# Input by quarters, its turning inside the first projection unit, and a sliced first weight part

## The diff under test

The input x is loaded in four quarters instead of two halves; the other three quarters are asked for behind weight parts 0, 1 and 2. Part 0 comes in two DMAs and is split slice by slice, each slice with a signal of its own. TensorE does ten transposes of the identity whose result nobody reads, then turns the first quarter of x (turns 0 and 1) and begins with the products. Turns 2 to 7 stand inside the first unit, two for each of its parts 0, 1 and 2, ahead of that part's second and third slice. ScalarE and VectorE split turns 2 and 3 ahead of part 1, turns 4 and 5 ahead of part 2, and turns 6 and 7 behind part 2, ahead of part 3.

```diff
--- before.py
+++ after.py
@@ -193,7 +193,10 @@
         slot_no = reg_v[:, 4096:4352]
         slot_now = reg_v[:, 4352:4352 + BLOCK]
 
-        x_landed = [sem(f"x_landed{k}") for k in range(2)]
+        x_landed = [sem(f"x_landed{k}") for k in range(PARTS)]
+        first_landed = [sem(f"first_landed{k}") for k in range(2)]
+        first_hi = sem("first_hi")
+        first_split = sem("first_split")
         part_landed = [sem(f"part_landed{r}") for r in range(PLACES)]
         part_hi = sem("part_hi")
         part_split = sem("part_split")
@@ -329,6 +332,13 @@
 
             return ring[i % PLACES // 2][:, place_cols(i, False)]
 
+        def part_loads(i):
+
+            return i // PLACES + (1 if i % PLACES else 0)
+
+        def slice_of(part, c):
+            return part[:, c * 512:(c + 1) * 512]
+
         def lo_part(i):
             return ring_r[i % PLACES // 2][:, place_cols(i, False)]
 
@@ -437,11 +447,11 @@
 
         @block.sync
         def _(sp):
-            def x_half(half):
-                cols = slice(half * D // 2, (half + 1) * D // 2)
-                sp.dma_start(x_sb[:, :, cols], x_v[:, :, cols]).then_inc(x_landed[half], 16)
-
-            x_half(0)
+            def x_quarter(q):
+                cols = slice(q * D // PARTS, (q + 1) * D // PARTS)
+                sp.dma_start(x_sb[:, :, cols], x_v[:, :, cols]).then_inc(x_landed[q], 16)
+
+            x_quarter(0)
             for i in range(ALL_PARTS):
                 u, q = part_unit(i)
                 src = (win_v if i < IN_PARTS else wout_v)[:, q * PC:(q + 1) * PC, u * 512:(u + 1) * 512]
@@ -450,9 +460,15 @@
                     sp.dma_start(ext_dram.ap().rearrange("(a h) n -> h a n", a=2), ext_sb).then_inc(ext_stored, 16)
                 if i >= PLACES:
                     sp.wait_ge(part_read, i - PLACES + 1)
-                sp.dma_start(raw_part(i).rearrange("p (c n) -> p c n", n=512), src).then_inc(part_landed[i % PLACES], 16)
+                place = raw_part(i).rearrange("p (c n) -> p c n", n=512)
                 if i == 0:
-                    x_half(1)
+                    for j in range(2):
+                        these = slice(j * PC // 2, (j + 1) * PC // 2)
+                        sp.dma_start(place[:, these, :], src[:, these, :]).then_inc(first_landed[j], 16)
+                else:
+                    sp.dma_start(place, src).then_inc(part_landed[i % PLACES], 16)
+                if i < PARTS - 1:
+                    x_quarter(i + 1)
                 if i == 3 * PARTS:
                     sp.dma_start(sinks[:, :], sinks_b.broadcast_to([P, HEADS_A])).then_inc(consts_landed, 16)
                     sp.dma_start(gain_rows[0:8, :], gain_a[0].rearrange("(c p) -> c p", p=P)).then_inc(consts_landed, 16)
@@ -659,7 +675,7 @@
 
             def split_hi(i):
 
-                act.wait_ge(part_landed[i % PLACES], 16 * (i // PLACES + 1))
+                act.wait_ge(part_landed[i % PLACES], 16 * part_loads(i))
                 a.copy(hi_part(i), raw_part(i)).then_inc(part_hi, 1)
 
             def evacuate(k):
@@ -667,11 +683,20 @@
                 proj_out(k, 0, lambda o, i, s: a.activation(o, i, ACT.Copy, scale=s)).then_inc(proj_act, 1)
 
 
-            x_hi(range(KC // 4))
-            split_hi(0)
-            x_hi(range(KC // 4, KC // 2))
+            def first_slice_hi(c):
+                if c % (PC // 2) == 0:
+                    act.wait_ge(first_landed[c // (PC // 2)], 16)
+                a.copy(slice_of(hi_part(0), c), slice_of(raw_part(0), c)).then_inc(first_hi, 1)
+
+            x_hi([0])
+            first_slice_hi(0)
+            x_hi([1])
+            for c in range(1, PC):
+                first_slice_hi(c)
             for i in range(1, LEAD):
+                x_hi([2 * i, 2 * i + 1])
                 split_hi(i)
+            x_hi(range(2 * LEAD, KC // 2))
             act.wait_ge(ext_stored, 16)
 
             def swap_keys():
@@ -836,7 +861,7 @@
 
             def split_lo(i):
 
-                dve.wait_ge(part_hi, i + 1)
+                dve.wait_ge(part_hi, i)
                 v.tensor_tensor(lo_part(i), raw_part(i), hi_part(i).bitcast(f32), ALU.subtract).then_inc(part_split, 1)
 
             def evacuate(k):
@@ -907,11 +932,20 @@
                     if last:
                         statistics(t)
 
-            x_lo(range(KC // 4))
-            split_lo(0)
-            x_lo(range(KC // 4, KC // 2))
+            def first_slice_lo(c):
+                dve.wait_ge(first_hi, c + 1)
+                v.tensor_tensor(slice_of(lo_part(0), c), slice_of(raw_part(0), c), slice_of(hi_part(0), c).bitcast(f32),
+                                ALU.subtract).then_inc(first_split, 1)
+
+            x_lo([0])
+            first_slice_lo(0)
+            x_lo([1])
+            for c in range(1, PC):
+                first_slice_lo(c)
             for i in range(1, LEAD):
+                x_lo([2 * i, 2 * i + 1])
                 split_lo(i)
+            x_lo(range(2 * LEAD, KC // 2))
             for i in range(ALL_PARTS):
                 if i % PARTS == 0 and 0 < i <= IN_PARTS:
                     if i == 3 * PARTS:
@@ -1128,13 +1162,19 @@
                 p.matmul(out_, fh, ml, start=False, stop=False)
                 return p.matmul(out_, fl, mh, start=False, stop=last)
 
-            pe.wait_ge(consts_made, 4)
-            for n in range(KC // 2):
-                if n in (0, KC // 4):
-                    pe.wait_ge(x_landed[n * 4 // KC], 16)
+            def turn_x(n):
+                if n % 2 == 0:
+                    pe.wait_ge(x_landed[n // 2], 16)
                 if n >= 4:
                     pe.wait_ge(xT_split, n - 3)
                 turn(n, x_sb, 4 + n % 4, xT_filled)
+
+            pe.wait_ge(consts_made, 1)
+            for _ in range(10):
+                p.transpose(ps[:, 4, 0:P], ident[:, :], ident[:, :])
+            turn_x(0)
+            turn_x(1)
+            pe.wait_ge(consts_made, 4)
 
 
             def queries_keys(pair):
@@ -1218,10 +1258,14 @@
                         p.matmul(ps[:, O_BANK, 128:128 + 2 * NR], ones[:, :], ln_sums[:, :, :].rearrange("p w n -> p (w n)"),
                                  start=True, stop=True).then_inc(route_spread, 1)
                     attention(i, kc % PC)
+                    if i < PARTS - 1 and kc % PC in (1, 2):
+                        turn_x(2 * i + 1 + kc % PC)
                     if k == 0 and kc % 2 == 0:
                         pe.wait_ge(xT_split, kc // 2 + 1)
-                    if kc % PC == 0:
-                        pe.wait_ge(part_split, i + 1)
+                    if i == 0:
+                        pe.wait_ge(first_split, kc + 1)
+                    elif kc % PC == 0:
+                        pe.wait_ge(part_split, i)
                     wh, wl = [w[:, kc % PC, :] for w in split_views(i)]
 
                     def x_by(t):
```

## The computation

```python
proj = jnp.matmul(x, w_in[l])                       # (256 x 2048) @ (2048 x 4608)
qa, ka, va, qb, kb, vb = jnp.split(proj, splits, axis=-1)
oa = chunked_relbias_attention(...)                 # 16 heads
ob = sliding_gqa_sinks(...)                         # 16 heads
mixed = jnp.concatenate([rms_norm(oa, gain_a[l]), rms_norm(ob, gain_b[l])], axis=-1)
x = layer_norm(ALPHA * x + jnp.matmul(mixed, w_out[l]), ln1_g[l], ln1_b[l])
ffn = hier_moe(x, ...)                              # 32 experts, 3 matrices of 4 MB each
x = layer_norm(ALPHA * x + ffn, ln2_g[l], ln2_b[l])
```

## Baseline

| | |
|---|---|
| time, median of 3 runs | 1326.53 us (1324.71 to 1327.02) |
| profiled execution | 1326.59 us, span 1324.3 us |
| TensorE (PE) busy | 1080.6 us, 82% of the span |
| VectorE (DVE) busy | 581.3 us, 44% |
| ScalarE (ACT) busy | 305.5 us, 23% |
| moved by DMA | 472.87 MB, mean 357 GB/s |
| chain that ended last | DMA 51%, PE 45%, DVE 2%, ACT 1% |

### Its profile

One profiled execution on the slowest core, in us unless ns is written; L12 is line 12 of the kernel. 1 busy time (PEld: TensorE's weight loads), 2 busy tenths in 40 slices (PEclk: granted clock), 3 DMA queues, 4 the chain that ended last, 5 costly groups with the idle time before them and its releaser, 6 DMA issues.

```text
span 1324.3 us, 21370 instructions
## 1 busy us (share of the span) xinstructions
PE 1080.6 (82%) x8183; PEld 592.0 (45%) x8183; DVE 581.3 (44%) x805; ACT 305.5 (23%) x516; POOL 163.7 (12%) x381
## 2 busy tenths in 40 slices
PE   7999999999989766669877977887677666769964
PEld 6998889777844222224323422332222222224421
DVE  5453555666375332225333532443333322225527
ACT  5333476884151000011100100110000000101112
POOL 2000023331021010001001110010011100001100
PEclk9999999999989888899979997998888988899987
DMA  9655554547789999999999999999999999995995
GB/s 350 182 200 188 175 167 161 206 144 254 326 355 426 428 430 427 427 428 428 428 427 427 428 427 428 428 426 428 426 430 427 429 426 429 428 427 245 427 427 217
DMA packets 63560, 472.87 MB, mean 357 GB/s; under 512 B 9248, under 2 KB 9344, under 8 KB 38272
## 3 DMA queue, kind: packets, MB, share of 16 engines
q1 hardware_dynamic: 61776, 466.00, 85.4%
q0 software_dynamic: 1152, 4.19, 0.9%
q10 hardware_dynamic: 560, 1.59, 0.4%
HBM read 469.36 MB, written 2.15 MB: 356 GB/s over the span
## 4 chain that ended last, share of the span: by engine, by line
DMA 51%; PE 45%; DVE 2%; ACT 1%; issue 0%; ACTq 0%; DVEq 0%
DMA ring<-in_w_up 29%; DMA ring<-in_w_gate 22%; PE ps L1405 9%; PE ps L1127 8%; PE ps L1129 7%; PE ps L1128 7%; PE ps L1452 4%; PE ps L1365 2%; PE ps L1419 2%; PE ps L1388 1%; PE ps L1160 1%; PE ps L1168 1%; PE ps L1186 1%; PE ps L1371 1%; PE ps L1271 0%; DMA reg_x<-in_x 0%
## 5 line engine op out<-in xcount | busy, mean ns | idle before, releaser
L1405 PE MATMUL ps<-ring,reg_q 128*32 128x512 f32 x2144 | 313.6, 719 | 188.0 <-DMA ring<-in_w_gate 97.6
L1405 PEld LDWEIGHTS ps<-ring,reg_q 128*32 128x32 f32 x2144 | 75.2, 120 | 406.0 <-issue 238.4
L1059 DVE COPY reg_q<-ps 128x512 f32<-128x512 f32 x37 | 39.0, 1054 | 487.6 <-PE ps L1405 487.6
L840 DVE TENSOR_TENSOR ring_r<-ring,ring_r 128x2048 fp32r<-128x2048 f32 x52 | 118.9, 2306 | 44.9 <-ACT ring_r L663 44.8
L1127 PE MATMUL ps<-reg_t_r,ring_r 128*128 128x256 f32 x416 | 120.4, 289 | 1.4 <-DVE ring_r L840 1.4
L1452 PE MATMUL ps<-ring,work 128*32 128x512 f32 x1008 | 116.2, 595 | 3.6 <-DMA ring<-in_w_down 2.5
L1128 PE MATMUL ps<-reg_x_r,ring_r 128*128 128x256 f32 x416 | 117.6, 283 | 0.0
L1129 PE MATMUL ps<-reg_t_r,ring_r 128*128 128x256 f32 x416 | 117.6, 283 | 0.0
L663 ACT CAST ring_r<-ring 128x2048 fp32r<-128x2048 f32 x52 | 98.1, 1903 | 31.6 <-DMA ring<-in_w_in 30.7
L627 POOL COPY pick_gate<-work 128x2 f32 x37 | 6.9, 185 | 706.5 <-PE ps L1437 705.3
L791 ACT COPY reg_q<-ps 128x512 f32<-128x512 f32 x37 | 38.8, 1049 | 231.0 <-PE ps L1405 231.0
(11 more groups left out here) (215 smaller groups left out, 1370.2 us busy)
## 6 DMA issues: line engine op xcount, KB each, us to landing
ring<-in_w_gate SPq DMA_DIRECT2D x64, 2048.0 KB, 38.6
ring<-in_w_down SPq DMA_DIRECT2D x54, 2048.0 KB, 40.4
ring<-in_w_up SPq DMA_DIRECT2D x53, 2048.0 KB, 40.4
ring<-in_w_in SPq DMA_DIRECT2D x36, 1024.0 KB, 4.9
reg_v<-in_w_up SPq DMA_DIRECT2D x11, 2048.0 KB, 39.7
reg_v<-in_w_down SPq DMA_DIRECT2D x10, 2048.0 KB, 40.6
ring<-in_w_out SPq DMA_DIRECT2D x16, 1024.0 KB, 5.1
reg_v<-ext_dram POOLq DMA_DIRECT2D x8, 512.0 KB, 6.9
```

The costliest lines, as they stand in the source:

```text
L840: v.tensor_tensor(lo_part(i), raw_part(i), hi_part(i).bitcast(f32), ALU.subtract).then_inc(part_split, 1)
L1059: v.tensor_copy(gu_turned[:, 1], ps[:, 1, :].rearrange("p (m c) -> p m c", c=FC)).then_inc(up_sb, 1)
L1405: ins = p.matmul(ps[q * BLOCK:(q + 1) * BLOCK, m, :], xeT[:, 2 * h + c, q * BLOCK:(q + 1) * BLOCK], w[:, c * 4 + q, :], start=h == 0 and c ...
```

## Forecast, written ahead of the run

TensorE was taken to bound the kernel from its first product on. The terms -6.7 + 3.0 + 6.9 gave +3.2 us, taken as +3.1: 1329.6 us, range 1326.5 to 1332.0.

## On the chip

The edit cost 0.76% of the run time.

| | before | after |
|---|---|---|
| time, median of six runs each | 1326.80 us (1324.71 to 1327.67) | 1336.31 us (1334.59 to 1339.08) |
| span of the profiled execution | 1324.3 us | 1332.9 us |
| first product of the first unit | 15.22 us | 8.71 us |
| first unit complete (its results read by ScalarE) | 38.52 us | 46.06 us |

The kernel became slower by 9.5 us: ratio 1.0076, 95% interval 1.0064 to 1.0087.

A forecast was written before the change was run, and what follows sets the result against it.

The forecast's parts named there:

- The earlier start: Start of the first unit: with a quarter of x landing sooner, the first product comes near 8.5 us, 6.7 us earlier.
- The turns inside the unit: Between products of the first unit: six turns of four, 24 x 0.123, cost 3.0 us.
- The idle time ahead of the parts: First unit: TensorE idles 2.3 us before each of weight parts 1, 2 and 3, 6.9 us, as their splits come late.
- the speed of the products: Products of the first unit: priced at 0.119 us each, so two slices, 24 products, take 2.9 us.
- the case that the first ones are slow: Start of the first unit: if the ten unread turnings fail to bring the short spacing, first products add 1 to 2 us.
- The rival I had named, that the parts are split in time: Parts 1 to 3: the 6.9 us vanish, ending near 1322.7 us; chance of faster by over 0.2% was 0.08.
- The delay goes through to the end: Behind the first unit: TensorE stays full later, so a delay or gain of that unit should reach the end whole.
- The ten unread turnings at the start cost nothing: Ahead of the first turn: the ten unread turnings cost nothing, since TensorE is idle then.

## Review

### Why the prediction was wrong

I had forecast 1329.6 us, 3.1 us slower than before, within 1326.5 to 1332.0; the kernel took 1336.31 us, 9.5 us slower. The direction was right, the size was a third of the measured one, and the time lies outside the range.

**Main cause.** In the changed kernel ScalarE and VectorE split weight parts 1, 2 and 3 only behind copies of x whose turns (transposes of four blocks) TensorE makes two slices before it needs the part. TensorE stands idle for 2.0 us ahead of each of the three parts, and behind two or all three of these gaps it then runs some 3.4 us of its work at about half speed. With nothing but the split moved ahead of the second of the two x copies, the waits for the parts fell from 6.1 to 0.5 us and the kernel took 1325.68 us, 10.6 us less, which can't be told from the kernel before (ratio 0.9990, interval 0.9978 to 1.0003).

**The earlier start: right.** I had the first product near 8.5 us; it came at 8.71 us (8.77 and 8.68 in two other executions) instead of 15.22, a gain of 6.5 us.

**The turns inside the unit: right, a little too dear.** I had 3.0 us; at full speed a turn of four takes 0.35 us, 2.1 us for six.

**The idle time ahead of the parts: right.** I had 2.3 us three times, 6.9 us. From the last product to the next it is 2.31 us, 2.19 us more than the usual 0.12, together 6.6 us.

**The step that failed: the speed of the products.** I priced every product at the spacing of the kernel before, 0.119 us, put nothing in the sum for slow products behind the gaps, and left the case that the first ones are slow, 1 to 2 us, outside the sum. The terms below are differences in the time from the first product to the first reading of the unit's result by ScalarE (23.30 us in the kernel before, 37.35 us in the first profile of the changed one, 14.05 us more).

1. The first slice ran slow: its twelve products were 0.213 us apart, and the turn behind it took 0.71 us and not 0.35. With some 0.08 us more for the first product behind each turn and gap, that is 2.3 us. It remains where no product behind a gap is slow: 2.2 us with the split of each part moved ahead of the second x copy (5.3 us longer than before, less 1.0 for the small gaps that are left and 2.1 for the turns), and 2.7 us with the gaps filled by unread turnings (11.1, less 6.3 and 2.1), where four products of the second slice were slow too. In two other executions of the changed kernel nearly all of the second slice was slow, to 14.45 us, and the start cost 3.3 us. I named this risk, priced it too low and left it out of the sum, though the kernel before already showed its first sixteen turnings at the slow spacing, over 3.65 us of unbroken work, and the ten unread turnings take 2.40 us and end 1.35 us ahead of the first turn.
2. The products behind the gaps ran slow, and this the prediction does not have at all. The kernel before has gaps of 1.5 and 1.4 us ahead of its first product with no slow work behind them, but none of 2.3 us. In the first profile the slow products and turns behind the gaps cost 3.0 us (14.05, less 6.6, 2.1 and 2.3), in the two other executions 4.5 us (16.5, less 6.6, 2.1 and 3.3). With 14 unread turnings in each gap the next product came no sooner, but no product behind a gap was slow, and the kernel took 1330.85 us, 5.5 us less.

With these terms the first profile gives -6.5 + 2.1 + 6.6 + 2.3 + 3.0 = +7.5 us (the unit was complete 7.54 us later), and the two other executions -6.5 + 2.1 + 6.6 + 3.3 + 4.5 = +10.0 us (10.07 and 10.05). The terms are read from the same traces, so this shows where the time of the first unit went and is no second test. The median moved by 9.5 us, between the two; the two other executions themselves ended 14.2 and 10.9 us above the one of the kernel before beside them, so more than the first unit differs there.

The granted clock follows the gaps: it is 0.83 from 20 to 30 us in one of the two other executions, and 1.00 in the same window with the gaps filled. The Trainium skill, page "TensorE: Matmul & The Clock Gate", section "HAM oscillation — how this bites in real kernels", describes the same pattern: a kernel that waits ahead of each tile lets the clock drop, and starts each tile at half rate again. The waits in its example are 3 to 5 us; here 2.3 us between products were enough behind most of the gaps, and the measurement decides.

**The rival I had named, that the parts are split in time: not so here, and its time was too low.** I had put such a kernel at 1322.7 us. With the split moved ahead of the second x copy the three waits are 0.5 us together, and the kernel took 1325.68 us: the slow start (2.2 us) and 1.0 us of small gaps stay, and the first unit was complete only 1.0 us sooner than in the kernel before.

**The delay goes through to the end: right.** With unread turnings ahead of the first product of the kernel before, and nothing else changed, the first unit was complete 6.37 us later and the kernel took 6.2 us more.

**The ten unread turnings at the start cost nothing: right,** as far as the time shows, and they buy nothing that it shows: without them the kernel took 1335.71 us, against 1336.31.

**What stays open.** Two executions of the changed kernel with the same first unit ended 3.2 us apart, with the whole difference behind 374 us. No run isolates it. Nor does any run show why the slow stretches begin where they do: at once behind one gap, up to 1.2 us later behind others, and behind one gap not at all.

### What to carry to other kernels

When loads or preparing steps are moved into a running product, lay out the in-order queues of the helping engines: a step that TensorE needs next must not stand behind one that waits for TensorE's own latest work. The copy of x and the split of a part in the other order, three times on each of the two engines, were worth 10.6 us here. In a kernel like this one, price a repeated wait of about 2 us ahead of TensorE at some one and a half times its length, since the products behind it may run at half speed (6.6 us of gaps brought another 3.0 to 4.5 us), and compare several executions before a single trace is taken as the price.

### What the hardware showed that I had not expected

- After a gap of 2.2 us TensorE fell to the lower of its two levels: products 0.213 us apart instead of 0.119, the granted clock 0.83 as the mean of a 10 us window, for some 3.4 us each time. It fell at once behind one gap, 0.2 to 1.2 us after work had begun again behind others, and behind one gap of the first profile not at all. Gaps of 0.3 us, and gaps of 2.2 us of which 1.7 us were filled with unread turnings, were followed by no slow products.
- The granted clock in the profile is 1.00 for the first 10 us of every profile here, though the turnings and products in it are at the slow spacing (in the changed kernel eight turnings in 1.97 us, products 0.213 us apart from 9.06 us on; in the kernel before sixteen turnings in 3.65 us). In one execution of the changed kernel it is 1.00 from 10 to 20 us as well, though the products are slow to 14.45 us. The spacing of like instructions told the level there, the column did not.
- The same kernel had its first unit complete at 46.06, 48.59 and 48.57 us in three executions; the slow stretches, at the start and behind the gaps, account for the difference. The last two were taken on one and the same chip, and their slow stretches lie within 0.1 us of each other.
